# First weights of v in four loads, and five unread products ahead of the first transposes, in a hybrid mLSTM, gMLP and mixture-of-experts layer

**Profile.** One profiled execution on the slowest core, in us unless ns is written; L12 is line 12 of the kernel. 1 busy time (PEld: TensorE's weight loads), 2 busy tenths in 40 slices (PEclk: granted clock), 3 DMA queues, 4 the chain that ended last, 5 costly groups with the idle time before them and its releaser, 6 DMA issues.

```text
span 1288.5 us, 28209 instructions
## 1 busy us (share of the span) xinstructions
PE 1126.4 (87%) x11051; PEld 507.2 (39%) x11052; DVE 499.7 (39%) x1234; ACT 201.8 (16%) x293; POOL 216.9 (17%) x385
## 2 busy tenths in 40 slices
PE   8999999999889987989989797989898979797750
PEld 4445555544433443434444343334343434343220
DVE  1393463664323332323333332323333333233217
ACT  2104321111111111111111111111111111111101
POOL 1000112001212221212221111212121212121112
PEclk9999999999979998989999998989898989898885
DMA  9308407669998999999999999999999999999996
GB/s 352 123 34 269 123 5 278 281 245 376 422 432 372 426 432 425 431 428 428 428 433 429 430 427 430 428 431 428 433 424 434 428 429 429 427 430 427 429 414 239
DMA packets 55604, 473.00 MB, mean 367 GB/s; under 512 B 7728, under 2 KB 25452, under 8 KB 41104
## 3 DMA queue, kind: packets, MB, share of 16 engines
q1 hardware_dynamic: 45576, 447.29, 83.0%
q0 software_dynamic: 7776, 20.46, 4.2%
q10 hardware_dynamic: 2216, 4.75, 1.0%
HBM read 447.43 MB, written 25.04 MB: 367 GB/s over the span
## 4 chain that ended last, share of the span: by engine, by line
PE 57%; DMA 37%; DVE 3%; issue 1%; SPq 1%; POOL 0%; ACT 0%; POOLq 0%; DVEq 0%; ACTq 0%
DMA W<-in_w_up_dram 31%; PE B L1592 26%; PE B L1280 11%; PE B L1609 10%; PE B L1432 4%; PE B L1311 2%; DMA misc<-hsrow,idx_g 2%; DMA hres<-misc,idx_s 2%; DVE misc L1166 1%; DVE W L1242 1%; SPq L323 1%; DMA yrow<-misc,idx_s 1%; PE B L1503 1%; DMA W<-in_w_in_dram 0%; DVE W L1243 0%
## 5 line engine op out<-in xcount | busy, mean ns | idle before, releaser
L1592 PE MATMUL B<-W,misc 128*32 128x512 f32 x4992 | 584.7, 618 | 107.9 <-DMA W<-in_w_up_dram 83.0
L1592 PEld LDWEIGHTS B<-W,misc 128*32 128x32 f32 x4992 | 183.0, 113 | 463.8 <-issue 455.0
L1609 PE MATMUL B<-W,misc 128*32 128x256 f32 x4992 | 287.4, 381 | 12.1 <-DVE misc L1192 9.1
L1609 PEld LDWEIGHTS B<-W,misc 128*32 128x32 f32 x4992 | 182.5, 111 | 136.0 <-issue 59.9
L1166 DVE TENSOR_TENSOR misc<-B,misc 128x512 f32<-128x512 f32 x77 | 53.2, 691 | 346.8 <-PE B L1592 346.8
L710 ACT ACTIVATE misc<-misc 128x256 f32<-128x256 f32 x78 | 32.5, 416 | 819.4 <-DVE misc L1168 819.4
L1280 PE MATMUL B<-W 128*128 128x512 f32 x320 | 140.2, 593 | 0.0
L526 POOL COPY idx_g<-idx_tab 128x1 uint32 (+1 forms) x77 | 14.1, 184 | 529.5 <-DVE misc L1197 518.6
L710 ACT ACT_TABLE_LOAD x78 | 100.1, 1283 | 6.8 <-DVE order_tab L1144 5.4
L538 POOL DMA_INDIRECT yrow<-misc,idx_s x75 | 74.9, 998 | 134.9 <-DVE misc L1185 134.9
L1183 DVE TENSOR_TENSOR misc<-B,misc 128x256 f32<-128x256 f32 x78 | 33.1, 424 | 153.5 <-POOL idx_s L534 122.0
(11 more groups left out here) (295 smaller groups left out, 521.5 us busy)
## 6 DMA issues: line engine op xcount, KB each, us to landing
W<-in_w_up_dram SPq DMA_DIRECT2D x56, 4096.0 KB, 33.0
W<-in_w_down_dram SPq DMA_DIRECT2D x28, 4096.0 KB
W<-in_w_up_dram SPq DMA_DIRECT2D x16, 2048.0 KB, 18.2
W<-in_w_down_dram SPq DMA_DIRECT2D x8, 2048.0 KB
W<-in_w_in_dram SPq DMA_DIRECT2D x5, 2048.0 KB, 19.7
yrow<-W SPq DMA_DIRECT2D x1, 8192.0 KB, 40.8
W<-yrow SPq DMA_DIRECT2D x4, 2048.0 KB, 32.4
W<-in_x_dram SPq DMA_DIRECT2D x8, 512.0 KB, 5.7
```

Source lines behind the costliest of these rows:

```text
L1592: ins = mm(B[0][BT * j:BT * (j + 1), :].rearrange("p (g n) -> p g n", g=2), xT[:, BT * k:BT * (k + 1)], up(par)[:, k, :, QC * j:QC * (j + 1)],
L1609: ins = mm(B[5][BT * j:BT * (j + 1), 0:QC], aT[:, BT * q:BT * (q + 1)], down(par)[:, q, QC * j:QC * (j + 1)], start=(q == 0), stop=(q == N ...
```

**Starting point.**

| | before |
|---|---|
| time, median of 3 (lowest, highest) | 1288.62 us (1288.45, 1288.98) |
| span of the profiled execution | 1288.5 us |
| TensorE busy with products | 1126.4 us (87%) |
| share of the chain that ended last: TensorE, transfers | 57%, 37% |
| of that chain, transfers of `w_up` | 31% |
| granted TensorE clock, mean | 0.947 |
| granted TensorE clock, first 10 us | 1.00 |
| transfer rate, mean over the span | 367 GB/s |

**Computes.**

```python
xn = rms_norm(h, norm1_gain)
proj = xn @ w_in                       # (1024 x 3080): q, k, v, o, ig, fg, u, vg
h_m = sigmoid(o) * layer_norm(mlstm_chunkwise(q, k, v, ig, fg))   # q, k after conv and silu
h_g = spatial_gating(u, vg, ...)
h = h + concatenate([h_m, h_g]) @ w_out
hn = rms_norm(h, norm2_gain)
h = h + moe_ffn(hn, ...)               # top 4 of 32 experts, each 1024 -> 2 x 1024 -> 1024
return rms_norm(h, final_gain)
```

**Modification.** The load of the v columns is issued as four loads of 0.5 MB, each of two of the eight k, with a semaphore each (`s_vq`); in chunk 0 each pair of products waits for its own load. The semaphores of the four loads are used again at the end for the four loads of expert rows (`f_rows`). TensorE runs five products of the identity with itself into the PSUM tile `B[4]` after the identity is built and before it waits for the gain rows; nothing reads them, and `B[4]` is started anew at its next use.

```diff
-        s_rT, s_vg2 = sem("s_rT"), sem("s_vg2")
+        s_rT, s_vq = sem("s_rT"), sems("s_vq", 4)
...
-        f_rows = s_grp[0:NT]
+        f_rows = s_vq
...
             load_x(0)
-            sp.dma_start(grp[VG][:, 0:4, :], wcols(1024)[:, 0:4, :]).then_inc(s_grp[VG], 16)
-            sp.dma_start(grp[VG][:, 4:8, :], wcols(1024)[:, 4:8, :]).then_inc(s_vg2, 16)
+            for n in range(4):
+                sp.dma_start(grp[VG][:, 2 * n:2 * n + 2, :], wcols(1024)[:, 2 * n:2 * n + 2, :]).then_inc(s_vq[n], 16)
             for c in range(1, NT):
                 load_x(c)
...
             pe.wait_ge(s_const, 1)
+            for _ in range(5):
+                mm(B[4][:, 0:P], ident[:], ident[:], start=True, stop=True)
             pe.wait_ge(s_rows, 16)
             nc.tensor.transpose(B[5][:, 0:8], rows_src[0:8, :], ident[0:8, 0:8]).then_inc(s_rT, 1)
...
                     if k % 4 == 0:
                         pe.wait_ge(s_xTe, 2 * c + k // 4 + 1)
-                        pe.wait_ge((s_grp[VG], s_vg2)[k // 4], 16)
+                    if c == 0 and k % 2 == 0:
+                        pe.wait_ge(s_vq[k // 2], 16)
```

**Forecast.** TensorE was taken to bound the start: 1.05 us from the earlier start plus up to 3.1 us of slow pace give 4.1, 2.4 or 1.0 us by case. It took 3.3 us and predicted 1285.3 us, range 1283.9 to 1287.8.

**Effect.** New time over old: 0.9971, so close to no change.

| | before | after |
|---|---|---|
| time, median of 21 runs each (lowest, highest) | 1289.11 us (1286.71, 1292.42) | 1285.18 us (1282.56, 1287.60) |
| ratio to before, 95% interval | | 0.9971 (0.9963 to 0.9978) |
| span of the profiled execution | 1288.5 us | 1284.1 us |
| granted TensorE clock, mean | 0.947 | 0.948 |

The change is faster by 0.29%: 3.7 us, with an interval of 2.8 to 4.8 us (the ratio's distance from 1, times 1289; the two medians differ by 3.9).

A forecast was written before the change was run, and what follows sets the result against it.

The forecast's parts named there:

- The start sets the end: Up to 75 us the chain of waits is almost only TensorE; what the first products gain, all that follows should gain.
- The slow pace: First 12 passes of v: 8.25 us, where 0.43 us each would take 5.15; 3.1 us go to a slow pace.
- What makes it rise: First v products: the five unread products fill TensorE's first idle gap and may raise its pace, saving up to 3.1 us.
- The earlier start: Chunk 0: the first 0.5 MB of v lands at about 5.6 us, products start at 6.15 in place of 7.22; 1.05 us.
- The five products in the idle time: Before the transposes: ten passes of about 0.22 us from 1.75 to about 4.0 us fill the gap and delay nothing.
- Chunk 1 of x: Second chunk of x, there at 11.14 us, is just early enough for the earlier products.
- a pace that rises at once: Pace rises at the first v product: all 3.1 us are saved, 4.1 us in all.
- one that rises later: Pace rises only some 3 us behind the first v product: about half is saved, 2.4 us in all.
- one that the products leave alone: The five products do nothing to the pace of the v products: 1.0 us in all.

**Why the prediction was right, and which steps of it were off.**

The first 12 passes are the first six products of v (of 128x512, two passes each), up to the transposes of the second chunk of x. The times up to their end are from one trace a row; the gain is from the measured ratio.

| what stands at the start | first v product | idle just ahead of it | first 12 passes take | ahead of before at their end | measured gain (interval) |
|---|---|---|---|---|---|
| before | 7.22 us | 1.09 us | 8.25 us | | |
| five products alone | 7.51 | 1.00 | 6.83 | 1.13 us | 1.0 us (-0.1 to 2.2) |
| four loads alone | 6.43 | none | 7.48 | 1.57 | 0.3 (-0.9 to 1.4) |
| two products behind the transposes, old loads | 7.88 | 0.78 | 5.39 | 2.21 | 1.5 (0.4 to 2.7) |
| the five and these two, old loads | 7.70 | 0.50 | 5.39 | 2.38 | 1.9 (0.8 to 3.1) |
| the change | 6.59 | 0.23 | 5.95 | 2.93 | 3.7 (2.8 to 4.8) |
| the four loads, forty products | 15.45 | 0.41 | 5.42 | -5.40 | -4.9 (-6.6 to -3.1) |

**The main cause.** The kernel is faster because TensorE runs its first v products at the full pace (0.43 us a pass, not 0.85) from about 8 us on, in place of 13.1 us: the first 12 passes take 5.95 us in place of 8.25. That is 2.30 of the 2.93 us by which the traces differ at their end; the other 0.63 us are the earlier start of the first product. The measured 3.7 us (2.8 to 4.8) agree with these 2.93 us.

**The start sets the end: right.** The prediction took it from the chain of waits, which up to 75 us is nearly all TensorE. The table bears it out over 8 us of shifts: forty products in place of five put the end of the first 12 passes 5.40 us behind that of before, and the time rose by 4.9 us. Only the run with the four loads alone gained a little less than its one trace says. That run also has the semaphores that the change uses again at the end, so they bring no more than its 0.3 us (-0.9 to 1.4). The waits for weights, 31% of the chain before, do not swallow the lead: the first long one among the experts is as long in both traces (27.82 and 27.81 us) and starts 2.61 us earlier with the change.

**The slow pace: right in its kind.** The prediction saw 12 passes take 8.25 us where later ones would take 5.15, and set 3.1 us as the most to be had back, about half of that if the pace rose some 3 us behind the first product. Where all 12 passes ran at the full pace they took 5.39 us, so the most was 2.86. The change got back 2.30: the pace rose about 1.5 us behind the first product. The Trainium skill, "TensorE: Matmul & The Clock Gate", section "What's actually happening", describes TensorE's clock as half, 1.2 GHz, by default and full, 2.4 GHz, after sustained activity. The factor of two between 0.85 and 0.43 us for a pass agrees, while the granted clock of the windows reads 1.00, the level of 2.4 GHz, from the start of the span through these passes.

**What makes it rise: the step that failed.** The prediction put the pace down to the five products, which fill TensorE's idle time ahead of the first rows; with no effect from them it allowed only the 1.05 us of the earlier start. The runs do not bear that out as the whole cause. With those products alone the kernel gained 1.0 us, and the 12 passes still took 6.83: the pace rose only at about 10.5 us. With the four loads alone, without any unread product, they took 7.48 in place of 8.25. So each part shortened the passes by itself, by 1.42 and 0.77 us, and the two together by 2.30. The idle time just ahead of the v products does not decide it either: with none left (the four loads alone) the pace rose at about 10.7 us, and with 0.78 us left, behind two unread products, all 12 passes ran at the full pace. And steady work was no guarantee: with forty products in a row from 1.75 us on the pace rose only at 8.0 us, no earlier than in the change. What makes the pace rise stays open; the runs show when it rose, and that an earlier rise is paid out at the end.

**The earlier start: over-sized in these traces.** 1.05 us were expected, from half of the first 1 MB landing in half of its time, at 5.6 us. The first 0.5 MB of v landed at 6.46 us, behind the first half of the transposed rows (about 6.36 us, an estimate: VectorE's start at 5.62 and half of its 1.48 us), and the start moved by 0.63 us. The transfer rate of before was not reached: this row of the windows of the kernel after has 294 GB/s (last column) from 4.0 to 6.5 us, where before has 373. In that stretch all three traces with four loads have 270 to 294 GB/s and all four with two loads 352 to 373; why is not shown.

```profile
4.00:6.50 2.50, 2.37 (x11) 1.75 (x9) 0.95 (x3) 1.63 (x3) 0.69 (x2) 1.00 1.00 294
```

The trace of before has the earliest first v product of the four with two loads; against the other three (7.51 to 7.88 us) that of the change comes 0.9 to 1.3 us earlier. So 0.63 us is the low end of what the earlier load brings.

**The five products in the idle time: right.** The prediction reckoned ten passes of about 0.22 us up to 4.0 us, which delay nothing. They took 2.50 us, up to 4.25 (eight passes of transposes in 1.97 us are 0.25 each). The transposes started at 4.40 us, within the 4.16 to 4.46 us of the traces without these products. Chunk 1 of x, reckoned with at 11.14 us, was there at 11.87, still ahead of its transposes at 12.38.

**What made the total fit.** 3.3 us were forecast and 3.7 measured, while the start's trace has 2.93: 0.63 in place of 1.05 for the start and 2.30 for the pace, where the forecast stood at about 2.25. That 2.25 was a choice between a pace that rises at once, one that rises later and one that the products leave alone, and what chooses between them is not known, so its closeness is in part luck. The rest, up to the measured time, is not explained by the start. In the two traces the lead of 2.9 us holds up to 282 us and then swings among the experts: 2.61 us at 336, 4.55 at 499, 2.78 at 687, 4.84 at 809, 3.07 at 1117 and 4.01 at the last sums. Behind the waits for weights TensorE runs slowly now in the one execution and now in the other: the first 16 products behind one wait took 3.68 us before and 1.96 after, 32 behind a later one 5.34 before and 6.40 after. The rest lies within the interval, and single executions of either kernel differ by 5 us and more.

**What stays open.** The two parts alone gained 1.0 and 0.3 us, the change 3.7. Their traces add up (1.13 and 1.57 make 2.70, against 2.93); their times hardly do. There is one trace of each kernel, so how often the pace rises early in each is not known. The Trainium skill, "TensorE: Matmul & The Clock Gate", section "What's actually happening", says that the number of slow products varies from run to run of one kernel. No run here shows that for one kernel's start, but such a scatter would let one trace stand off the median, as with the four loads alone, and it is a rival, untested here, for the differences between the single traces of the table.

**What to carry to other kernels.**

Look for the first heavy products of a kernel and compare the distance of their passes with that of later ones: a factor of two there is time to be had where TensorE sets the end, and at a kernel's start the granted clock need not show it (1.00 here at half the pace). Try an earlier first piece of the weights and unread products in the waits together: here they gained 3.7 us, and either alone 1.0 and 0.3 us, within the noise; two unread products in the last wait ahead of the heavy ones, with nothing else, gained 1.5 us (0.4 to 2.7). Judge by the median time of many executions, as one trace shows one start. Too many unread products are paid in full: forty in place of five cost about 8 us (1293.14 against 1285.18).

**What the runs showed that was not expected.**

- The pace rose only at 8.0 us with forty short products in a row from 1.75 us.
- The slow pace comes back in the middle of the kernel: behind a wait of 28 us for expert weights 16 products took 3.68 us at a granted clock of 0.50 (the level of 1.2 GHz), and 1.96 us at 1.00 behind the same wait in the execution of the kernel after. Here the granted clock does show the pace.
